# Splitting the full expert's two down units before the rounding of the inner activations

**Profile.** How to read it: one execution, slowest core, us unless ns; L and a number is a source line. 1 busy time by engine, 2 the same in 40 slices (tenths; PEclk the granted TensorE clock), 3 DMA queues, 4 the chain that set the end, 5 groups by cost and what they waited for, 6 DMA issues and landing times.

```text
span 1420.5 us, 16862 instructions
## 1 busy us (share of the span) xinstructions
PE 1306.7 (92%) x6685; PEld 918.8 (65%) x6685; DVE 750.2 (53%) x726; ACT 593.3 (42%) x648; POOL 90.7 (6%) x118
## 2 busy tenths in 40 slices
PE   8899999998899699899999999999999899999995
PEld 7787999997776555566655666555556565566552
DVE  6866544547864654555544544455444554555443
ACT  5354334335353344544443434443344545243432
POOL 3501000002501100000000000000000000000000
PEclk9989999999889899999999999999999999999998
DMA  9421555553200899999997999998999999899990
GB/s 372 165 70 60 208 181 189 192 181 127 80 1 1 349 384 415 404 386 397 372 402 299 391 400 382 374 391 325 383 388 389 395 389 404 322 388 421 410 392 31
DMA packets 60361, 419.48 MB, mean 295 GB/s; under 512 B 8474, under 2 KB 8704, under 8 KB 9600
## 3 DMA queue, kind: packets, MB, share of 16 engines
q1 hardware_dynamic: 60288, 418.50, 74.0%
HBM read 417.43 MB, written 1.05 MB: 295 GB/s over the span
## 4 chain that ended last, share of the span: by engine, by line
PE 82%; DVE 8%; ACT 6%; issue 2%; POOL 1%; DMA 0%; SPq 0%; DVEq 0%; ACTq 0%; POOLq 0%
PE bank L1564 17%; PE bank L1584 14%; PE bank L1570 13%; PE bank L1294 11%; PE bank L1589 7%; DVE w_lo L1156 5%; PE bank L1280 4%; PE bank L1492 4%; ACT w_hi L700 4%; PE bank L1372 3%; PE bank L1325 2%; PE bank L1547 1%; PE bank L1599 1%; PE bank L1618 1%; PE bank L1624 1%
## 5 line engine op out<-in xcount | busy, mean ns | idle before, releaser
L1156 DVE TENSOR_TENSOR w_lo<-raw,w_hi 128x2048 fp32r<-128x2048 f32 x113 | 255.6, 2289 | 83.4 <-ACT w_hi L700 83.4
L700 ACT ACTIVATE w_hi<-raw 128x2048 fp32r<-128x2048 f32 x113 | 212.1, 1912 | 73.9 <-PE bank L1570 62.5
L1564 PE MATMUL bank<-w_hi,t_hi 128*128 128x512 f32 x448 | 180.8, 403 | 11.6 <-DVE w_lo L1156 11.6
L294 DVE TENSOR_TENSOR w_lo<-raw,w_hi 128x2048 fp32r<-128x2048 f32 x59 | 138.4, 2348 | 96.9 <-ACT w_hi L290 96.9
L1564 PE MATMUL bank<-w_hi,t_lo 128*128 128x512 f32 x448 | 177.4, 396 | 0.0
L1564 PE MATMUL bank<-w_lo,t_hi 128*128 128x512 f32 x448 | 177.3, 396 | 0.0
L1570 PE MATMUL bank<-w_hi,act_hi 128*128 128x512 f32 x224 | 98.0, 438 | 62.4 <-DVE w_lo L1156 62.4
L1156 DVE TENSOR_TENSOR w_lo<-raw_more,w_hi 128x2048 fp32r<-128x2048 f32 x55 | 124.4, 2290 | 39.3 <-ACT w_hi L700 39.3
L290 ACT ACTIVATE w_hi<-raw 128x2048 fp32r<-128x2048 f32 x59 | 112.7, 1911 | 55.5 <-PE bank L1492 31.3
L1584 PE MATMUL bank<-raw,t_half 128*64 128x512 f32 x592 | 132.7, 595 | 0.0
L1294 PE MATMUL bank<-t_hi,w_hi 128*128 128x256 f32 x416 | 118.9, 286 | 5.0 <-DVE t_lo L853 5.0
(11 more groups left out here) (253 smaller groups left out, 1973.7 us busy)
## 6 DMA issues: line engine op xcount, KB each, us to landing
raw<-in_experts SPq DMA_DIRECT2D x225, 1024.0 KB, 9.4
raw_more<-in_experts SPq DMA_DIRECT2D x111, 1024.0 KB, 9.4
raw<-in_w_in SPq DMA_DIRECT2D x18, 1024.0 KB, 5.1
raw<-in_ffn_w_gate SPq DMA_DIRECT2D x11, 1024.0 KB, 4.9
raw<-in_ffn_w_up SPq DMA_DIRECT2D x11, 1024.0 KB, 4.8
raw<-in_ffn_w_down SPq DMA_DIRECT2D x11, 1024.0 KB, 4.9
raw<-in_w_out SPq DMA_DIRECT2D x8, 1024.0 KB, 4.9
const<-in_constants SPq DMA_DIRECT2D x1, 1308.0 KB, 11.4
```

The source lines that it names most:

```text
L294: dve.tensor_tensor(w_lo[:, c % SPLIT, :], raw[:, c % RAW, :], w_hi[:, c % SPLIT, :].bitcast(F32), ALU.subtract).then_inc(lo_done, 1)
L700: act.activation(w_hi[:, c % SPLIT, :], raw_slot(m), ACT.Copy).then_inc(hi_done, 1)
L1156: dve.tensor_tensor(w_lo[:, c % SPLIT, :], raw_slot(AT[FULL, s, block]), w_hi[:, c % SPLIT, :].bitcast(F32), ALU.subtract).then_inc(lo_don ...
L1564: ins = pe.matmul(bank[i][:, :], t, w[b][:, k, i, :], start=(block == 0 and k == 0 and (a, b) == (0, 0)), stop=(block == 3 and k == 1 and ...
```

**Old kernel.**

| what | value |
|---|---|
| time, median of 3 | 1424.82 us (1423.96 to 1426.04) |
| the profiled execution | 1422.38 us, its span 1420.5 us |
| busy: PE, DVE, ACT | 1306.7, 750.2, 593.3 us |
| loads of `in_experts`, 1024 KB each | 225 + 111, median 9.4 us from issue to landing |
| high split L700, low split L1156, one unit each | 1912 and 2289 ns mean |
| products L1570 (down), w_hi with act_hi | 224, first start 509.9, last 1399.1, mean 438 ns |
| products L1564 (gate and up), w_hi with t_lo | 448, mean 396 ns |

**Computes.**

```python
D_MODEL, SEQ, N_EXPERTS, TOP_K, D_FF_EXPERT = 1024, 256, 8, 2, 3584

def swiglu(h, w_gate, w_up, w_down):
    return (jax.nn.silu(h @ w_gate) * (h @ w_up)) @ w_down

def moe(h, w_router, w_gate, w_up, w_down):
    ...
    for e in range(N_EXPERTS):
        y = y + gates[:, e:e + 1].astype(t.dtype) * swiglu(t, w_gate[e], w_up[e], w_down[e])
    return y.reshape(B, S, D)
```

**Modification.** The splits of the two down units of step s move, on ScalarE and on VectorE, from the beginning of step s+1 (behind the rounding of the full inner activations, `round_full` and `rest_full`) to the end of step s: unit 4 before the half expert's gate function (`act_half_gate`, `hid_of_half`), unit 5 behind it. TensorE's program and the order of the loads stay.

```diff
--- before.py
+++ after.py
@@ -737,8 +737,6 @@
                 n, i = s // EC, s % EC
                 if s:
                     round_full(s - 1)
-                    expert_hi(s - 1, 4)
-                    expert_hi(s - 1, 5)
                 if s < STEPS:
                     for b in (1, 2, 3):
                         expert_hi(s, b)
@@ -757,7 +755,9 @@
                 if s + 1 < STEPS:
                     expert_hi(s + 1, 0)
                 if s < STEPS:
+                    expert_hi(s, 4)
                     act_half_gate(s)
+                    expert_hi(s, 5)
                 if s and i == 0:
                     act.wait_ge(half_used, halves_used(s - 1, 5))
                     act.activation(y_half[:, :], bank[6][:, :], ACT.Copy).then_inc(y_half_copied, 1)
@@ -1183,8 +1183,6 @@
                 adds = n and i == 1 and s < STEPS
                 if s:
                     rest_full(s - 1)
-                    expert_lo(s - 1, 4)
-                    expert_lo(s - 1, 5)
                 if s < STEPS:
                     for b in (1, 2, 3):
                         expert_lo(s, b)
@@ -1202,7 +1200,9 @@
                 if s + 1 < STEPS:
                     expert_lo(s + 1, 0)
                 if s < STEPS:
+                    expert_lo(s, 4)
                     hid_of_half(s)
+                    expert_lo(s, 5)
             for q in range(4):
                 add_scattered(PAIRS - 1, q, FINAL_BANKS[q])
```

**Effect.** Change in run time: -4.9%.

The kernel after takes 1355.36 us, the median of 4 runs (1352.18 to 1358.37), against 1424.4 us for the kernel before (the median of 4 runs, one more than above): ratio 0.9513, 95% interval 0.949 to 0.9536. That is 69 us less. The forecast was 1363 us.

A forecast was written before the change was run, and what follows sets the result against it. TensorE was taken to set the expert phase's pace, weight loads close behind. Removing its wait gave 1424.8 - 62 = 1363 us, with up to 15 us of clock gain left out as nearly all capped by loads; range 1350 to 1379.

The forecast's parts named there:

- this wait: Ahead of each of 28 groups of down products, TensorE waits for unit 4's low part; 62.4 us in all, about 62 go.
- the slow down products: Down products average 438 ns against 396 elsewhere, slow ones behind the idle stretch; up to 15 us more if the clock stays up.
- a floor of 29.9 us a step: Expert phase: 12 loads of 1.05 MB a step at about 421 GB/s; caps nearly all of the clock's gain.
- unit 5's early split: Behind the half gate, from 1030.4; low part ends near 1034.6, about when VectorE's next low activations are due, 1034.8.
- a late unit 5: ScalarE sits on unit 5 before the rounding, loads keep 378 GB/s; 0.2 us more in 28 steps, 1430 us; slower: chance 0.02.

**Why the prediction was right, and where it was off.**

**What made the kernel faster.** The main cause of the 69 us is that TensorE no longer stands still in front of each step's down products until unit 4 of the weights is split, 62.4 us in 28 steps. It is shown by moving that unit alone: with only unit 4 split in the half expert's phase and unit 5 left behind the rounding, the kernel took 1346.4 us against 1424.8. The whole change took 1355.4 us. The forecast named this wait and took it as the gain. That step was right, and so was the direction.

**The clock, named but sized too small.** The forecast gave the slow down products "up to 15 us", if the clock stays up, and left them out of its sum, as it expected the loads to cap nearly all of it. Filling the gap in the old kernel with products of zeros, with every split where it was, brought 1404.9 us: the clock is worth 19.9 us. In the old kernel the granted clock averaged 0.62 for 4.5 us behind one idle stretch of 2.13 us. The time that TensorE spends on the down products, overlaps counted once, fell from 181.5 to 164.3 us in the changed kernel, so most of this gain did come. The Trainium skill ("TensorE: Matmul & The Clock Gate", "HAM oscillation — how this bites in real kernels") describes a loop in which a wait in front of each group of matmuls sends the clock to its half level and each group starts cold. The traces here agree in kind; in them waits of 2.13 us did it in 11 of 27 steps, not in each one.

**The loads, right in kind, too large in size.** The forecast put a floor of 29.9 us a step under the new pace, from 421 GB/s with a full queue. The changed kernel runs at 30.2 us a step, its loads at 421 GB/s in most slices, and ScalarE waits 75.2 us for loads where it had waited 1.1. With a quarter of the expert loads' bytes left out the changed kernel took 1341.1 us, so the loads take 14.3 us back. But the floor itself is the smaller part of that. With unit 4 alone split early the kernel ran at 29.9 us a step, on the floor, and took 5.3 us more than the changed kernel with the lighter loads. The forecast's own numbers would have said so: it reckoned 32.9 - 2.2 = 30.7 us a step without the wait, and 15 us more over 27 steps make 30.1, still above the floor, so by them there was nothing to cap. The floor took a little because the pace was lower than it reckoned: its 32.9 runs to the last product of the last group, while from group start to group start the old kernel took 32.7 us a step, and the changed kernel with lighter loads took 29.7, just under the floor. Leaving the same bytes out of the old kernel changed nothing (1424.9 us), so the loads were no limit there. The Trainium skill's page "DMA: Bandwidth & Descriptors" ("Measured (HBM→SBUF, 128 partitions, SWDGE, issued from GpSimd)") has, for one core, 341 GB/s with a transfer of 1 MB and 425 with one of 16 MB. The 1 MB loads here, issued from another queue with about five under way at once (an estimate: 12.6 us to landing against 2.5 us a load), moved 421 GB/s, so for them the row of 16 MB is the nearer one.

**Unit 5, the step that failed.** The forecast held that unit 5's early split would end about when VectorE's next low activations were due, and so cost nothing. It was reckoned with the loads landing as they did in the old kernel, 9.4 us behind their issue. In the changed kernel they take a median of 12.3 to 12.6 us, ScalarE comes to units 4 and 5 late, and VectorE, which works in order, makes unit 5's low part before the low part of the inner activations. TensorE waits 12.8 us for the latter. In one and the same step the first down product came 8.1 us behind the landing of unit 4 with unit 5 split early, and 5.8 us with unit 5 split behind the rounding; the difference is unit 5's low split, 2.3 us. Put back there, unit 5 still came in time, and the kernel took 1346.4 us instead of 1355.4: this half of the change costs 9 us. The forecast had named a late unit 5 as the strongest way to a loss, with 1430 us, on the supposition that the loads keep their 378 GB/s; they rose to 411 on average.

**The sum.** The forecast was 62 us less, and 69 came. The gap gave 63.8, the clock 19.9, and the loads took 14.3 back; 63.8 + 19.9 - 14.3 = 69.4. Of the 14.3 us, 9.0 go with unit 5's early split and 5.3 with the floor of the loads, if unit 5 costs nothing while the loads are light. So the number was near by luck: the clock gave 14.6 us more than the floor took, where the forecast had nearly nothing left over, and unit 5 cost 9.0 us where it had nothing. Without that cost, as it was forecast, the kernel takes 1346.4 us, which lies below the stated range of 1350 to 1379.

**What to carry to other kernels.**

When an engine waits in every step for a piece of work that others could have done earlier, move that piece to where they idle, but only that piece: ask for each moved item when it is first needed, since an item moved too far stands in front of something more urgent once the loads run late. Add to a removed idle stretch what the clock loses behind it, read from the same instruction's mean duration in that group and elsewhere. And before trusting that loads "land in time", compare the new pace with the load rate of a full queue: here the median time from issue to landing rose from 9.4 to more than 12 us when the pace came near that rate.

**What the runs showed that was not expected.**

- A gap of 2.13 us in front of TensorE's products was followed by a granted clock of 0.62 for 4.5 us in one step and left it at 1.00 in the next, with the same gap in both. Over the 28 steps it cost 19.9 us, nearly a third of what the gap itself cost (62.4 us).
- Useless work paid: 224 extra products of zeros, 1.90 us for eight, made the old kernel 19.9 us faster.
- The second of the two units had no wait of a product behind it when its split was left where it was, and cost 9 us when the split was moved.
- Two opposite terms of 14 and 20 us hid behind a forecast that was 7.6 us off (1363 against 1355.4); only the runs that took one of them away at a time showed them.
